# Projection weight blocks loaded as two halves, each with its own semaphore

### What is the reference?

```python
def _layer(x, k_cache, v_cache, conv_ctx, h0, w_in, b_in, ...):
    z = jnp.einsum('btd,de->bte', x, w_in) + b_in          # 2048 -> 4608 columns
    q, k, v, g_attn, x_lru, g_lru = jnp.split(z, SPLIT_POINTS, axis=-1)
    o_attn = _attn_prompt(q, k, v, sinks)                  # or _attn_sample with the cache
    xc = conv_b + sum(conv_in[:, j:j + T] * conv_w[j] for j in range(CONV_WIDTH))
    h = _rglru(xc, h0, w_ga, b_ga, w_gx, b_gx, lam)
    u = jnp.concatenate([o_attn.astype(x.dtype) * jax.nn.silu(g_attn),
                         h.astype(x.dtype) * jax.nn.silu(g_lru)], axis=-1)
    y = _layer_norm(DEEPNORM_ALPHA * x + jnp.einsum('bte,ed->btd', u, w_out), ln_g, ln_b)
    return y, k_win, v_win, conv_new, h_new
```

### What does the change do?

The load of a block becomes two loads of 1024 of its 2048 columns each, one behind the other in the same queue, with a semaphore each. TensorE waits for the first half where it waited for the block, and for the second half in the first column group of the block, ahead of the ninth matmul. `wload` sends both halves under the wait that was there.

```diff
-    wb_in = [Sig(nc, "wb%d_loaded" % i) for i in range(3)]
+    wb_in = [Sig(nc, "wb%d_first_half_loaded" % i) for i in range(3)]
+    wb_in2 = [Sig(nc, "wb%d_second_half_loaded" % i) for i in range(3)]
...
         def ip_half(p, idx, gi, b, part):
             lo, hi = GROUPS[gi]
+            if part == 1 and gi == 0:
+                e.wait_ge(wb_in2[idx % 3].sem, 16 * (12 if idx % 3 == 0 else 11) * p + 16 * (idx // 3 + 1))
             for k in range(8 * part, 8 * part + 8):
                 ins = e.matmul(PS[:, b, 0:hi - lo], lhsT=wb[:, idx % 3, k * 128:(k + 1) * 128], rhs=xT[:, k, lo:hi],
                                start=(k == 0), stop=(k == 15))
...
-            wb_in[i % 3].on(e.dma_start(out=wb[:, i % 3, :], in_=win[MORDER[i]]), 16)
+            wb_in[i % 3].on(e.dma_start(out=wb[:, i % 3, 0:1024], in_=win[MORDER[i]][:, 0:1024]), 16)
+            wb_in2[i % 3].on(e.dma_start(out=wb[:, i % 3, 1024:2048], in_=win[MORDER[i]][:, 1024:2048]), 16)
```

### What did one profiled run look like?

The page is one execution under the profiler, slowest core; times in us unless marked ns, Lnnn a source line. Parts: engine busy times, 40 slices in busy tenths (PEclk is TensorE's granted clock), DMA queues, the critical chain, the costliest instruction groups (busy, mean ns, idle before and its releaser), DMA issues.

```text
span 1167.9 us, 16820 instructions; the slowest of 8 cores (1143.2 to 1167.9 us)
## 1 busy us (share of the span) xinstructions
PE 964.8 (83%) x5944; PEld 458.7 (39%) x5944; DVE 572.9 (49%) x1049; ACT 413.8 (35%) x619; POOL 59.7 (5%) x110
## 2 busy tenths in 40 slices
PE   0778998988879984799939799988988799589993
PEld 0434554434424351344424346433433334334441
DVE  0200035757567751277761001375756777337776
ACT  0331117676735510121122121557676455011120
POOL 1010000000000020000000100000000000100000
PEclk9989999989979985899968899989999899789997
DMA  9748413333357069443361762333333840943432
GB/s 155 160 67 137 72 29 65 55 54 56 55 99 117 3 106 206 104 162 145 119 159 24 117 104 47 56 55 55 54 56 55 126 74 2 187 102 144 153 145 83
DMA packets 30970, 109.86 MB, mean 94 GB/s; under 512 B 5020, under 2 KB 13980, under 8 KB 25256
## 3 DMA queue, kind: packets, MB, share of 16 engines
q0 software_dynamic: 23008, 66.10, 35.4%
q1 hardware_dynamic: 7880, 42.68, 9.9%
HBM read 157.12 MB, written 18.14 MB: 150 GB/s over the span
## 4 chain that ended last, share of the span: by engine, by line
PE 61%; DMA 13%; ACT 9%; DVE 9%; issue 7%; another core or an unknown queue 1%; POOL 0%; ACTq 0%; DVEq 0%; POOLq 0%; SPq 0%
PE p_PS L374 32%; PE p_PS L505 20%; DMA s_XW<-wout 7%; PE p_PS L417 3%; PE p_PS L461 3%; DMA s_xst<-xp 3%; DMA s_wb<-win 3%; DVE s_mm L751 2%; PE p_PS L476 1%; ACT s_rr L606 1%; ACT s_ii L606 1%; ACT s_ex L631 1%; DVE s_ii L742 1%; DVE s_rr L747 1%; ACT s_mm L618 1%
## 5 line engine op out<-in xcount | busy, mean ns | idle before, releaser
L374 PE MATMUL p_PS<-s_XW,s_wb 128*128 128x512 bf16 (+1 forms) x3264 | 556.2, 326 | 47.2 <-DMA s_wb<-win 16.9
L374 PEld LDWEIGHTS p_PS<-s_XW,s_wb 128*128 128x128 bf16 x3264 | 245.6, 100 | 318.9 <-issue 102.4
L505 PE MATMUL p_PS<-s_XW,s_uT 128*128 128x512 bf16 (+1 forms) x576 | 142.8, 393 | 42.1 <-DMA s_XW<-wout 42.1
L505 PE MATMUL p_PS<-s_woB,s_uT 128*128 128x512 bf16 (+1 forms) x576 | 139.2, 385 | 0.3 <-DVE s_uT L804 0.2
L830 DVE SCALAR_TENSOR_TENSOR s_yy<-s_xr,p_PS 128x512 f32<-128x512 f32 (+1 forms) x72 | 49.0, 681 | 112.4 <-PE p_PS L505 74.7
L505 PEld LDWEIGHTS p_PS<-s_XW,s_uT 128*128 128x128 bf16 (+1 forms) x576 | 57.1, 100 | 115.4 <-issue 51.8
L631 ACT ACTIVATE s_ex<-p_PS 128x512 bf16<-128x512 f32 (+2 forms) x140 | 70.7, 556 | 71.4 <-PE p_PS L461 47.4
L505 PEld LDWEIGHTS p_PS<-s_woB,s_uT 128*128 128x128 bf16 (+1 forms) x576 | 56.9, 99 | 71.9 <-issue 7.5
L700 DVE TENSOR_TENSOR s_V<-p_PS,s_bkv 128x256 bf16<-128x256 f32 x15 | 6.4, 427 | 142.7 <-PE p_PS L417 142.7
L868 POOL DMA_DIRECT2D s_wb<-win x68 | 36.2, 536 | 585.4 <-PE p_PS L374 561.1
L734 DVE SCALAR_TENSOR_TENSOR s_xc<-s_xl,s_cw,s_xc 128x1059 f32<-128x1059 f32 x48 | 63.5, 1323 | 5.3
(11 more groups left out here) (97 smaller groups left out, 842.8 us busy)
## 6 DMA issues: line engine op xcount, KB each, us to landing
s_wb<-win POOLq DMA_DIRECT2D x68, 512.0 KB, 5.2
s_xr<-xp SPq DMA_DIRECT2D x16, 1024.0 KB, 4.9
yp<-s_yy SPq DMA_DIRECT2D x16, 1024.0 KB, 4.0
s_xst<-xp POOLq DMA_DIRECT2D x16, 512.0 KB, 10.4
s_woB<-wout POOLq DMA_DIRECT2D x4, 2048.0 KB, 22.4
s_XW<-wout POOLq DMA_DIRECT2D x8, 1024.0 KB, 33.6
s_wkv<-wkv POOLq DMA_DIRECT2D x2, 2048.0 KB, 27.0
s_stg<-abp SPq DMA_DIRECT2D x1, 2048.0 KB, 29.4
```

Of the source, the lines that this page charges most:

```text
L374: ins = e.matmul(PS[:, b, 0:hi - lo], lhsT=wb[:, idx % 3, k * 128:(k + 1) * 128], rhs=xT[:, k, lo:hi], start=(k == 0), stop=(k == 15))
L505: ins = e.matmul(PS[0:nr, b, :], lhsT=uT[:, k, c0:c0 + nr], rhs=rhs, start=(ki == 0), stop=(ki == 15))
```

### How fast was the old version?

| | |
|---|---|
| time, median of 3 runs (lowest to highest) | 1167.13 us (1166.74 to 1167.45) |
| profiled execution: its own time, and the span of its slowest core (core 5) | 1168.98 us, 1167.9 us |
| spans of the 8 cores | 1143.2 to 1167.9 us |
| TensorE busy (matmuls), share of the span | 964.8 us, 83% |
| VectorE, ScalarE, GpSimd busy | 572.9, 413.8, 59.7 us |
| software queue: packets, MB, share of 16 engines | 23008, 66.10, 35.4% |
| chain that ended last | TensorE 61%, DMA 13%, ScalarE 9%, VectorE 9% |
| of it, DMA of weight blocks `s_wb<-win` | 3% |
| load of one block: count, size in SBUF, median time to landing | 68, 512.0 KB, 5.2 us |

### What did the forecast say?

TensorE's order, stopping only for late blocks, was taken to bound the kernel. Start +1.1, first pass -0.1, second pass -1.2 us sum to about 0, so 1167.0 us was expected, range 1163.5 to 1170.5.

### Did it help?

New time over old: 1.0065, so slower.

With the change the kernel took 1175.70 us, the median of 12 executions (1168.50 to 1179.66), against 1168.12 us for the kernel before, timed beside it; the ratio is 1.0065, with a 95% interval of 1.0040 to 1.0089. So it is slower by 0.65%, some 7.6 us, above the whole range of the prediction (1167.0 us, 1163.5 to 1170.5).

The account below looks back on a forecast made before the run.

Parts of the forecast that it names:

- the stops for late blocks: TensorE's waits before block 3, 5.29 us in the first pass, 7.15 in the second: 1.2 and 1.2 to 2 us shorter.
- the first gain is given back at block 6: First pass, queue-bound block 6: three slower blocks ahead (+1.1 us) and the earlier first half (-1.2) cancel, returning block 3's gain.
- a 2 KB packet takes 0.19 us: Block loads: straight line between 0.34 us (mostly 4 KB) and 0.12 us (1 KB); a half lands after 1.5 us, not 2.7.
- the start loses 1.1 us: Kernel start: the fourth x tile, queued behind three blocks each 0.37 us slower, lands 1.1 us later, and TensorE with it.
- a late start goes through to the end nearly in full: From start to kernel end: the fourth x tile's 1.1 us delay also delays TensorE and enters the total as +1.1 us.
- The strongest way to another side: Small packets cost nearly twice per byte, queue-bound stretches lose 2 us each, ending at 1171 us; slower by over 0.2%: chance 0.23.

### Why was the prediction wrong?

The measured outcome, slower by 0.65% (1175.70 against 1168.12 us), comes by the best estimate for about half, 3.8 of 7.6 us, from the start of the kernel; the other half is not traced. At the start, halving the blocks halves their packets, from 4 KB to 2 KB, and the fourth x tile, which stands behind three blocks in GpSimd's queue and for which TensorE waits, landed 27.6 us after its issue instead of 24.0, and the first projection matmul began at 44.5 instead of 40.7 us (means of eight cores). With only the first three blocks halved the same delay appeared and the kernel took 1168.56 against 1165.33 us, ratio 1.0033 (1.0007 to 1.0060); with only those three whole and all others halved the tile came at its old time and the ratio was 1.0007 (0.9990 to 1.0025).

Point by point:

- That the stops for late blocks would shrink: right in direction, with sizes too large. The prediction took 1.2 us off the stop before block 3 of the first pass and 1.2 to 2 off that of the second; they went from 6.5 to 5.8 and from 6.1 to 5.2 us, 0.7 and 0.9 us (means of cores that range over 2 to 3 us).
- That the first gain is given back at block 6, where three slower blocks ahead cancel the earlier first half: right. Block 6, or its first half, landed 34.4 us after block 3's issue before and after.
- That a 2 KB packet takes 0.19 us: right, 0.185 us in a calm stretch. A run without the other queue in the way fits it: with the attention tables' loads put off until the fourth x tile had landed, three halved blocks delayed that tile by 1.2 us, where the prediction said 1.1.
- That the start loses 1.1 us, by the longer transfer of the three halved blocks ahead of the fourth x tile: the step that failed. It lost 3.6 us at the tile and 3.8 at the first projection matmul. The term counted only what the packets cost alone and left out who shares the engines. SyncE's queue held small constants and then 2 MB of tables in packets of 16 KB, and the queues take turns by packets: from 10 to 18 us 358 and 358 before, 414 and 414 after. Smaller packets in the one queue let the other come to its large packets sooner, and from 18 to 26 us the blocks' queue moved 0.66 MB instead of 1.22. The tables landed 24.5 us after issue instead of 29.4, the third block at 37.7 us instead of 28.3, and the tile 3.6 us late. With the tables out of the way 2.4 of the 3.6 us were gone. With each block in two loads of 4 KB packets the tile took 23.9 us, so it isn't the number of loads.
- That a late start goes through to the end nearly in full: shown as far as the end of the first pass's projection, whose last block load was issued at 378.8 instead of 375.0 us (means of eight cores), and in line with the time with three blocks halved, 3.8 us (0.33%) longer. The two profiled executions can't show it further: their mean spans are 1159.9 and 1159.3 us, with TensorE waiting 39.5 and 35.2 us for output weights.
- The strongest way to another side (the queue-bound stretches lose 2 us each, 1171 us) named the right place and the right sign, but priced it by the packets' own cost.

What stays open. The time of the whole change, 1.0065, is more than 1.0033 and 1.0007 make together, though the intervals overlap, and its repetition on another chip (1.0044, 0.9988 to 1.0101) doesn't settle it. Whether the other 65 halved blocks cost up to 0.25% is not shown. Nor is it shown in full why the tile lands late. The tables' 16 KB packets, all 128, were done before it in either kernel, so as much of them went ahead of it. What differs is how far the queue was beyond the tile, as if the 16 engines had come apart: when the tile landed, GpSimd's queue had moved 3.70 to 3.79 MB before and 3.99 to 4.47 MB after, where the tile and all ahead of it are 3.70 MB, and the sixth tile, two loads further back, was on time (47.9 against 48.1 us). It was so in every profiled kernel whose first three blocks were halved and whose tables were not put off, and in no other (3.86 MB at most), but that engines lag, and what would make them, was not tested. One thing goes with it: as the constants come sooner, the fifth and sixth tiles are issued five us sooner in those kernels (29.7 and 31.6 instead of 35.0 and 36.9 us), long before the fourth has landed. With the tables put off the fifth tile is issued as early (29.4 us), but there the fourth lands at 31.4 us, so no run separates the two.

### What carries over to other kernels?

Before making a queue's packets smaller, look at what the other queues hold in the same microseconds: turns are by packet, so halving the packet halves what the queue moves in a turn while the other's packets stay large, and the loads behind the cut one are late as well as the cut one. What it costs depends on which of them a wait ends at: here the third block was over 9 us late and nothing waited for it, the fourth x tile 3.6 us late and TensorE waited. Cut a load only where its landing ends a wait; here 3 of 68 loads did (4 on some cores), and the three at the start, which ended none, brought the loss that could be traced. A cut by partitions leaves the packets whole, but helps only where the consumer can begin on half of them.

### What did the runs show of the hardware?

- Two queues alternated packet for packet even at very unequal sizes: 358 packets of the software queue with 1.31 MB against 358 of the hardware queue with 0.02 MB in the same 8 us.
- A packet of 2 KB (bf16 written, f32 read) took 0.185 us and one of 4 KB 0.34 us in calm stretches, 9% more per byte; of the 3.6 us that three blocks' 2 KB packets cost the tile behind them, two thirds were there only while another queue brought packets of 16 KB.
- Putting 2.5 MB of tables 23 us later moved the tile 7 us ahead (24.0 to 16.7 us) and still made the kernel slower (ratio 1.0092, 1.0041 to 1.0143).
- A queue can be far into later loads when an earlier one lands: in the changed kernel the fourth x tile landed when its queue had moved 0.3 to 0.8 MB more than the tile and all ahead of it, and before the change with at most 0.1 MB more.
- The eight cores do the same work, and yet in the profile before their spans are 1143.2 to 1167.9 us. A large part of that stands in one wait: TensorE waited 29.8 us for the loads of the output weights on core 7, the fastest, and 37.6 to 45.2 us on the others; between core 7 and core 5, the slowest, it is 12.3 of 24.7 us. The rows of the output projection (busy time and mean ns, then idle time before and what ended it) of core 7 and of core 5:

```profile
L505 PE MATMUL p_PS<-s_XW,s_uT 128*128 128x512 bf16 (+1 forms) x576 | 139.4, 386 | 29.8 <-DMA s_XW<-wout 29.8
...
L505 PE MATMUL p_PS<-s_XW,s_uT 128*128 128x512 bf16 (+1 forms) x576 | 142.8, 393 | 42.1 <-DMA s_XW<-wout 42.1
```

From the landing of the last of these weights to the landing of the last store the output projection of the first pass took 133 to 137 us on every core; the weights landed at 461.3 us on core 7 and at 469.8 to 474.7 on the others. Scatter of this size in the slowest core's time is why many executions are needed to show a change of 4 us.
